# Output sums in two float32r passes, and thirteen heads split inside the last DeltaNet step

### What does this kernel compute?

```python
def _gated_rmsnorm(o, gate, gain):
    y = o * lax.rsqrt(jnp.mean(o * o, axis=-1, keepdims=True) + NORM_EPS)
    return y * gain.astype(jnp.float32) * jax.nn.silu(gate)

# HGRN2, 8 heads
o = _from_chunks(o_intra + jnp.moveaxis(o_inter, 0, 2))
o = _gated_rmsnorm(o, g.reshape(B, T, HG_HEADS, HG_DV), norm_gain)
return o.reshape(B, T, HG_HEADS * HG_DV).astype(h.dtype) @ w_out

# gated DeltaNet, 16 heads
o = _from_chunks(jnp.moveaxis(o, 0, 2))
o = _gated_rmsnorm(o, z.reshape(B, T, GD_V_HEADS, GD_DV), norm_gain)
return o.reshape(B, T, GD_VAL).astype(h.dtype) @ w_out
```

### What was edited?

In both recurrent stages the squares are split as well: ScalarE makes the high part by a copy, VectorE the low part by a subtraction, and two float32r matmuls with ones replace the fp32 one. In the DeltaNet step TensorE does five pieces ahead of the sums and one behind them (before: two and four, in the first step four and four), and ScalarE does the gammas ahead of the root. In the last DeltaNet step thirteen of the sixteen heads are split between the parts of the recurrence, and the first output tile takes the heads in that order. The tiles of the stage are laid out anew in SBUF, and the new semaphores and constants are left out here.

```diff
@@ -31,6 +31,7 @@
 GROUPS = 8
 VH = 16
 TAPS = 4
+EARLY = 13
 SUB = 32
 LANES = 32
 TILES = 2 * NT
...
@@ -116,25 +124,24 @@
         with ExitStack() as region:
             def part(name, shape, dt=f32):
                 return region.enter_context(nc.sbuf_tensor(name, shape, dt))
+            with nc.sbuf_tensor("go_lo", [P, VH, TOK], f32r) as go_lo:
+                pass
             gd_o = part("gd_o", [P, VH, TOK])
             with ExitStack() as inner:
-                def late(name, shape, dt=f32):
-                    return inner.enter_context(nc.sbuf_tensor(name, shape, dt))
-                go_lo_a = late("go_lo_a", [P, KD, TOK], f32r)
-                go_hi_b = late("go_hi_b", [P, KD, TOK], f32r)
-                go_lo_b = late("go_lo_b", [P, KD, TOK], f32r)
+                go_hi = inner.enter_context(nc.sbuf_tensor("go_hi", [P, EARLY, TOK], f32r))
+            at = part("at", [P, TILES, P])
+            diag = part("diag", [P, 2, SUB, LANES])
+            v_a = part("v_a", [P, 2, TOK])
+            g_bc = part("g_bc", [P, 2, TOK])
+            half_6 = part("half_6", [P, TILES, CH])
+            prod5 = part("prod5", [P, TILES, SUB])
             pre = part("pre", [P, LINE + TOK])
-            v_a = part("v_a", [P, 2, TOK])
+            spare = part("spare", [P, TOK])
             z_a = part("z_a", [P, 2, TOK])
             vt = part("vt", [P, 2, NT, P])
-            g_bc = part("g_bc", [P, 2, TOK])
             q_g = part("q_g", [P, 2, TOK])
             attn = part("attn", [P, TILES, P])
-            at = part("at", [P, TILES, P])
             inv_t = part("inv_t", [P, TILES, P])
-            prod5 = part("prod5", [P, TILES, SUB])
-            half_6 = part("half_6", [P, TILES, CH])
-            diag = part("diag", [P, 2, SUB, LANES])
             resid_v = part("resid_v", [P, 2, P])
             v_new = part("v_new", [P, 2, P])
             v_dec = part("v_dec", [P, 2, P])
...
@@ -375,14 +387,18 @@
         def late_root(i):
             return gd_o[:, (8, 9, 12, 13)[i - 4], :]
 
-        class Halves:
-
-            def __init__(self, a, b):
-                self.a, self.b = a, b
+        head_order = [*range(7), *range(8, 14), 14, 7, 15]
+
+        class Highs:
 
             def __getitem__(self, at):
-                k = at[1]
-                return self.a[:, k, :] if k < KD else self.b[:, k - KD, :]
+                i = head_order.index(at[1])
+                return go_hi[:, i, :] if i < EARLY else h_hi[:, i - EARLY, :]
+
+        class Lows:
+
+            def __getitem__(self, at):
+                return go_lo[:, at[1], :]
 
         block = ctx.enter_context(nc.Block())
 
@@ -640,6 +656,8 @@
                     if chain:
                         act.wait_ge(o_made, j)
                         nc.scalar.activation(osq[:], bank[2][:], ACT.Square).then_inc(o_squared, 1)
+                        act.wait_ge(o_squared, j)
+                        nc.scalar.activation(osq_high[:], osq[:], ACT.Copy).then_inc(o_high, 1)
                     if gemm:
                         split(ahead(u, 6))
                     if chain:
@@ -785,6 +803,9 @@
                         act.wait_ge(og_made, 2 * g + e + 1)
                         wait(act, og_ready, 2 * (g - 1) + e + 1)
                         nc.scalar.activation(y[:, e, :], bank[(7, 2)[e]][:], ACT.Square).then_inc(og_squared, 1)
+                    for e in range(2):
+                        act.wait_ge(og_squared, 2 * g + e + 1)
+                        copy(y_high[:, e, :], y[:, e, :]).then_inc(og_high, 1)
 
                 def out_root(g):
                     for e in range(2):
@@ -821,8 +842,8 @@
                     out_square(g)
                     query_square(j)
                     act.preload_act_table_set("natural_log_exp_and_others")
+                    gammas(j)
                     out_root(g)
-                    gammas(j)
                     if g == 0:
                         key_root(4)
                         key_root(5)
@@ -851,26 +872,39 @@
                         key_diag(6)
                         key_diag(7)
 
+                def head_high(i):
+                    k = head_order[i]
+                    act.wait_ge(og_ready, 2 * (k % KD) + k // KD + 1)
+                    if i >= EARLY:
+                        act.wait_ge(unit_used, u0 + z_unit(GROUPS - 1, 1) + 1)
+                    copy(Highs()[:, k, :], gd_o[:, k, :]).then_inc(go_split, 1)
+
                 def last_step(j):
                     g = j - 1
                     n0 = q_unit(j)
                     part_of(n0 + 3)
+                    act.wait_ge(qg_ready, VH)
                     new_value(g, 0)
+                    for i in range(4):
+                        head_high(i)
                     gate_silu_out(g - 1, 1)
                     new_value(g, 1)
+                    for i in range(4, 9):
+                        head_high(i)
                     new_value(g, 2)
                     part_of(n0 + 4)
                     gate_silu_out(g, 0)
+                    for i in range(9, EARLY):
+                        head_high(i)
                     new_value(g, 3)
                     out_square(g)
                     gate_silu_out(g, 1)
                     act.preload_act_table_set("natural_log_exp_and_others")
                     out_root(g)
+                    head_high(EARLY)
+                    head_high(EARLY + 1)
+                    head_high(EARLY + 2)
                     part_of(n0 + 5)
-                    for k in range(VH):
-                        act.wait_ge(og_ready, VH)
-                        dst = h_hi[:, k, :] if k < KD else go_hi_b[:, k - KD, :]
-                        copy(dst, gd_o[:, k, :]).then_inc(go_hi, 1)
 
                 act.wait_ge(ab_loaded, N_GD)
                 part_of(5)
@@ -1082,6 +1116,10 @@
                         split(ahead(u, 5))
                         dve.wait_ge(neg_ready, j + 1)
                         TT(k_cen[:], key[:], e_neg[:], ALU.mult).then_inc(k_cen_ready, 1)
+                    if chain:
+                        dve.wait_ge(o_high, j)
+                        TT(osq_low[:], osq[:], osq_high[:].bitcast(f32), ALU.subtract).then_inc(o_low, 1)
+                    if gemm:
                         split(ahead(u, 6))
                     if chain:
                         dve.wait_ge(o_root, j)
@@ -1267,6 +1305,11 @@
                             dve.wait_ge(mem_ready, 6 * g + 2 * t + e - 1)
                             STT(out=mem[:, e, (t + 1) % 2, :], in0=mem[:, e, t % 2, :], scalar=tab[:, 4, t, h:h + 1],
                                 in1=bank[3 + e][:, 0:P], op0=ALU.mult, op1=ALU.add).then_inc(mem_ready, 1)
+
+                def out_low(g):
+                    for e in range(2):
+                        dve.wait_ge(og_high, 2 * g + e + 1)
+                        TT(y_low[:, e, :], y[:, e, :], y_high[:, e, :].bitcast(f32), ALU.subtract).then_inc(og_low, 1)
 
                 def out_norm(g):
                     for e in range(2):
@@ -1328,6 +1371,7 @@
                     query(j, (2, 3))
                     log_gamma(j, 0)
                     log_gamma(j, 1)
+                    out_low(g)
                     value_drain(j, 0)
                     value(j, 0, (0, 1, 2))
                     out_norm(g)
@@ -1350,6 +1394,11 @@
                     lo(n0 + 7)
                     out_gate(g, 0)
 
+                def head_low(i):
+                    k = head_order[i]
+                    dve.wait_ge(go_split, i + 1)
+                    TT(Lows()[:, k, :], gd_o[:, k, :], Highs()[:, k, :].bitcast(f32), ALU.subtract).then_inc(go_ready, 1)
+
                 def last_step(j):
                     g = j - 1
                     n0 = q_unit(j)
@@ -1360,23 +1409,30 @@
                     residual(g, 1)
                     out_gate(g - 1, 1)
                     value_decay(g, 1)
+                    head_low(0)
                     memory(g, 1)
+                    head_low(1)
                     residual(g, 2)
+                    head_low(2)
+                    head_low(3)
                     value_decay(g, 2)
                     gate_out(g, 0)
                     memory(g, 2)
+                    head_low(4)
                     residual(g, 3)
                     lo(n0 + 4)
+                    for i in range(5, 9):
+                        head_low(i)
                     gate_out(g, 1)
+                    out_low(g)
+                    for i in range(9, EARLY):
+                        head_low(i)
                     out_norm(g)
                     out_gate(g, 0)
                     out_gate(g, 1)
+                    for i in range(EARLY, VH):
+                        head_low(i)
                     lo(n0 + 5)
-                    dve.wait_ge(og_ready, VH)
-                    for k in range(VH):
-                        dve.wait_ge(go_hi, k + 1)
```

(57 more changed lines are left out.)

### What does the profiler show before the change?

The page is one execution under the profiler, slowest core; times in us unless marked ns, Lnnn a source line. Parts: engine busy times, 40 slices in busy tenths (PEclk is TensorE's granted clock), DMA queues, the critical chain, the costliest instruction groups (busy, mean ns, idle before and its releaser), DMA issues.

```text
span 2403.9 us, 31383 instructions
## 1 busy us (share of the span) xinstructions
PE 2289.0 (95%) x11126; PEld 1860.9 (77%) x11126; DVE 1299.1 (54%) x1587; ACT 957.5 (40%) x1321; POOL 431.4 (18%) x331
## 2 busy tenths in 40 slices
PE   8999998999999999999999997699999899999997
PEld 7888886788778888878888875577778777888885
DVE  5454436666364544365544358867766635554433
ACT  5232334555443233343233336254544533323332
POOL 2121102111121111011211021126311102121100
PEclk9999999999999999999999999899999999999999
DMA  5332332222223323323323322112222121332231
GB/s 162 101 94 87 91 104 65 84 70 72 77 70 97 104 84 90 98 79 105 103 89 86 96 82 64 62 53 62 63 79 62 53 88 61 105 98 94 84 97 64
DMA packets 68587, 203.15 MB, mean 85 GB/s; under 512 B 8320, under 2 KB 12544, under 8 KB 68512
## 3 DMA queue, kind: packets, MB, share of 16 engines
q1 hardware_dynamic: 68512, 202.13, 27.9%
HBM read 199.94 MB, written 2.16 MB: 84 GB/s over the span
## 4 chain that ended last, share of the span: by engine, by line
PE 88%; DVE 8%; ACT 3%; issue 1%; DMA 0%; SPq 0%; DVEq 0%; ACTq 0%
PE bank L1632 72%; PE bank L1840 8%; DVE resid L959 1%; DVE y L954 1%; DVE up L1145 1%; DVE h_lo L944 1%; PE bank L2001 1%; DVE attn L1227 1%; PE bank L1980 1%; DVE w_lo L940 1%; DVE gate L1145 1%; PE bank L1987 0%; PE bank L1801 0%; DVE gd_o L1208 0%; DVE sq L1205 0%
## 5 line engine op out<-in xcount | busy, mean ns | idle before, releaser
L940 DVE TENSOR_TENSOR w_lo<-raw,w_hi 128x1024 fp32r<-128x1024 f32 x405 | 587.3, 1467 | 478.4 <-ACT w_hi L520 478.3
L1632 PE MATMUL bank<-h_hi,w_hi 128*128 128x512 f32 x1760 | 702.2, 399 | 46.0 <-DVE h_lo L944 31.9
L1632 PE MATMUL bank<-h_hi,w_lo 128*128 128x512 f32 x1760 | 691.6, 393 | 0.0
L1632 PE MATMUL bank<-h_lo,w_hi 128*128 128x512 f32 x1696 | 665.5, 392 | 0.0
L520 ACT ACTIVATE w_hi<-raw 128x1024 fp32r<-128x1024 f32 x405 | 426.6, 1056 | 548.2 <-PE bank L1632 528.1
L1632 PEld LDWEIGHTS bank<-h_hi,w_hi 128*128 128x128 f32 x1760 | 334.8, 190 | 126.3 <-issue 33.2
L1632 PEld LDWEIGHTS bank<-h_hi,w_lo 128*128 128x128 f32 x1760 | 334.1, 190 | 71.4
L1632 PEld LDWEIGHTS bank<-h_lo,w_hi 128*128 128x128 f32 x1696 | 322.5, 190 | 69.0 <-issue 3.1
L1499 POOL TENSOR_TENSOR y<-y,up 128x512 f32<-128x512 f32 x88 | 173.9, 1976 | 746.0 <-DVE up L983 671.2
L1632 PE MATMUL bank<-act_hi,w_hi 128*128 128x512 f32 x704 | 277.4, 394 | 0.0
L1632 PE MATMUL bank<-act_hi,w_lo 128*128 128x512 f32 x704 | 276.0, 392 | 0.0
(11 more groups left out here) (266 smaller groups left out, 2306.1 us busy)
## 6 DMA issues: line engine op xcount, KB each, us to landing
raw<-in_ffn_in SPq DMA_DIRECT2D x172, 512.0 KB, 3.6
raw<-in_gd_in SPq DMA_DIRECT2D x49, 512.0 KB, 3.5
raw<-in_ffn_out SPq DMA_DIRECT2D x64, 384.0 KB, 3.1
raw<-in_ffn_out SPq DMA_DIRECT2D x64, 320.0 KB, 2.9
raw<-in_hg_in SPq DMA_DIRECT2D x32, 512.0 KB, 3.5
raw<-in_gd_out SPq DMA_DIRECT2D x16, 512.0 KB, 3.7
raw<-in_hg_out SPq DMA_DIRECT2D x8, 512.0 KB, 3.5
g_bc<-g_rows SPq DMA_DIRECT2D x8, 512.0 KB, 5.4
```

What stands on the lines that cost most here:

```text
L940: nc.vector.tensor_tensor(w_lo[:, r, :], raw[:, r, :], w_hi[:, r, :].bitcast(f32), ALU.subtract).then_inc(lo_split, 1)
L1632: ins = nc.tensor.matmul(dst, w, moving[ml][:, k, :], start=first and n == 0 and (wl, ml) == (0, 0), stop=last and n == len(ks) - 1 and wl ...
```

### How fast was the old version?

| what | before |
|---|---|
| median of 3 runs | 2401.44 us (2400.67 to 2409.67) |
| the profiled execution, its own time | 2405.82 us |
| its span in the trace | 2403.9 us |
| TensorE (PE) busy | 2289.0 us, 95% of the span |
| VectorE (DVE) busy | 1299.1 us, 54% |
| ScalarE (ACT) busy | 957.5 us, 40% |
| GpSimd (POOL) busy | 431.4 us, 18% |
| fp32 output sums, HGRN2 (L1808) | 16 records, first at 439.4 us, last at 627.9 us |
| fp32 output sums, DeltaNet (L2008) | 32 records, first at 1570.5 us, last at 1916.7 us |

### What was expected?

TensorE was taken to bound both recurrent stages. From 2401.4 us, less 8 at the stage's end, less 1 in HGRN2, plus 7.5 for six DeltaNet steps, came 2400 us, range 2390 to 2410.

### Did it help?

The edit cost 0.71% of the run time.

The changed kernel takes 2424.13 us in the median of 4 runs (2420.38 to 2428.29), against 2402.86 us before: a ratio of 1.0071 with a 95% interval of 1.0048 to 1.0094, so it is slower by 0.7%: clear of the noise, though less than 2%. Its four runs order by the granted TensorE clock: 2420.38 us at a mean of 0.974, 2422.94 and 2425.32 at 0.973, 2428.29 at 0.971. The profiled one is the fastest of them, which is why the spans lie only 14.6 us apart (2403.9 and 2418.5).

A forecast was written before the change was run, and what follows sets the result against it.

The forecast's parts named there:

- The fp32 sums were forecast to save 0.78 us in a step: Middle DeltaNet step: four float32r passes take about 0.92 us where two fp32 sums hold TensorE about 1.7, saving 0.78.
- Two subtractions on VectorE, and the copies and gammas on ScalarE: DeltaNet step: subtractions of 0.61 us each, and ScalarE equally late, delay output norm and query sum by about 1.25 us.
- Six steps at 1.25 us: DeltaNet stage: six steps each lose 1.25 us to the later query sum, costing 7.5 us in all.
- In the first step nothing was counted: First DeltaNet step: it has other waits, so no gain or loss was counted.
- At the end of the stage 8 us: Before the output projection: early head splits fill TensorE's 7.29 us idle time and avoid a slow start, gaining 8 us.
- HGRN2 was forecast to save 1 us: HGRN2 sums: about 0.4 us saved in each of eight steps, less waits for a copy and subtraction, 1 us in all.
- The way to slower that was named: DeltaNet: norm slips 2.5 us in seven steps, early head copies delay the last recurrence 3 us: 2413 us; slower, chance 0.10.

### Why was the prediction wrong?

The change was forecast to make no difference, 2400 us; the kernel took 2424 us against 2403. The main cause: in each DeltaNet step TensorE stands idle before the query sum (the sum for the next heads' queries) for 2.6 us, where it was 0.6 in the middle steps, and behind six of these seven waits its granted clock falls, to a mean of 0.50 to 0.64 over 4 us, so that the matmuls there run at half their speed for some microseconds. With the changed kernel's order left as it is, and only two more pieces of the projection put into that wait, it was 0.8 us, the clock stayed full, and the kernel took 2396.2 us: 0.4% under the kernel before, where the change as it stands is 0.7% above it.

- *The fp32 sums were forecast to save 0.78 us in a step.* Right: two sums held TensorE for 1.71 us before, and the four float32r passes hold it for 0.92.
- *Two subtractions on VectorE, and the copies and gammas on ScalarE, were forecast to delay the output norm and the query sum by about 1.25 us, so that the saving turns into wait.* Right in size, and VectorE did run without a gap from the log gammas to the norm. From the start of the last attention matmuls to the query sum it is 9.7 us after (1789.34 to 1799.07) and 8.5 us before (1773.69 to 1782.20), while TensorE's own work in between shrank by 0.8; the wait grew by 2.03 us (0.56 to 2.59). It left out that the sums themselves stand three pieces later, which keeps the wait from getting much shorter: with ScalarE's and VectorE's part of that chain shortened the wait fell only to 2.0 us (2412.6 us in all), as ScalarE then waited 0.63 us for the sums.
- *Six steps at 1.25 us, 7.5 us in all, were taken as the whole price.* This step failed: it priced the longer wait by its length and left out the granted clock behind it. From the first query sum to the last the steps took 25.1 us longer. In a middle step the wait, less the saving, explains 1.25 of the 2.6 us lost (46.96 to 49.56). The rest is the clock: 4 us behind the query sum at a mean of 0.64 lose 4 x 0.36 = 1.4 us. Over the six stretches between the query sums, their length times the missing clock (1 less the granted clock, from two digits) gives 18.6 us after and 3.8 before, so about 15 of the 25.1 us. The price of the clock is also seen without the change: when the kernel before did two pieces fewer ahead of the query sum, which brought new waits into each step, steps with the same waits took 54.05 us at a clock of 1.00 and 58.31 at 0.91.
- *In the first step nothing was counted.* This failed too: the stretch behind its query sum grew from 62.0 to 69.3 us. The change takes two of the eight pieces from ahead of that query sum, which now waits 2.7 us where no wait was, and their 1.85 us of work stand behind it. The rest of the growth is 3.7 us more of idle time further on (1.9 of them a new wait for the transposed values) and the clock, 0.57 in the first 4 us where it was 1.00.
- *At the end of the stage 8 us were forecast as gained.* Right: 8.6 us, from the start of the last output sums to the end of the first output tile. With the DeltaNet sums alone put back to fp32, at their old places, the kernel took 2395.3 us, 0.5% under the kernel before.
- *HGRN2 was forecast to save 1 us.* It saved none: four middle steps took 113.3 us before and after, the second pass of a sum starting 0.53 us behind the first (0.23 where nothing is waited for), and the last head's output was ready 0.1 us later.
- *The way to slower that was named* put 2.5 us more of slip into each step and a delay by the early head copies. Neither was there: the norm slipped as forecast, and the head copies cost the last step nothing (39.31 us from the last query sum to the last output sums, before and after).

The two parts of the loss stand apart in one more run: with the two-pass sums at the old places (two pieces ahead, four behind) the kernel took 2405.5 us. With fp32 sums at those places it took 2395.3, so the longer chain costs about 11 us at the old places by the ratios to the kernel before, and the new places, with ScalarE's gammas ahead of the root, about 18 more. At the old places the idle time of a later step is 2.0 us, 1.7 of it in one wait at the sums, and the clock held in four steps of seven; at the new places it is 2.6 us in one wait, and the clock fell in six of seven.

The Trainium skill, "TensorE: Matmul & The Clock Gate", section "HAM oscillation — how this bites in real kernels", describes a loop in which the wait of each pass re-throttles TensorE, so that each pass starts cold, and restructures the loop so that the work stays dense. The traces agree in the main: 0.50 to 0.64 behind the wait in six steps of seven, and 1.00 in all seven once two pieces filled it. The Trainium skill, "FP8 and Floating Point Precision", section "TensorE Precision Notes", counts four passes for true fp32; the trace agrees, with 1.71/2 = 0.86 us for a sum against 0.23 for a float32r pass.

What stays open: how much of the step's loss at the new places would remain at a full clock was not tried by itself, as the two pieces that restored the clock also filled the wait. With the norm moved earlier (waits of 2.0 us) two steps took 49.0 us each, one at 1.00 and one at 0.97; the one at full clock waited 1.2 us more for a value later in the step. So a slow clock can be hidden where another wait follows, and the 15 us are an account from the clock's rows, not a difference of two kernels. TensorE's busy time in the same six stretches comes to a like figure: it grew by 11.3 us (289.15 to 300.41), although the shorter sums take off 4.7 (6 x 0.78) and the two moved pieces add only 1.85, which leaves about 14 for the clock. Why the clock fell behind some waits and not behind others of the same length stays open too.

### What carries over to other kernels?

A shorter instruction on the engine that sets the pace can gain nothing, or lose, if its input chain gets longer, as here: compare the chain from the last producer to the next consumer with the work that the engine has to fill it, and move independent work into the gap in the same change. Price an idle stretch of TensorE by its length and by the granted clock behind it; here the second was the larger part by the account of the clock's rows. When pieces are moved about, follow what each of them feeds, as doing two pieces behind the query sum instead of ahead of it cost the kernel before 61 us.

### What did the runs show of the hardware that was not expected?

- The length of a wait did not by itself tell whether the clock fell. In the 4 us behind a wait of 2.6 us before the query sum it fell to 0.50 to 0.64 in six steps and stayed at 1.00 in the seventh. Behind 2.4 us, in the kernel before with two pieces fewer ahead of the query sum, it fell in one step of five; behind 2.0 us, with the norm moved earlier, in four of seven; behind 1.7 us, at the two-pass sums in their old places, in two of five; behind 0.7 to 0.9 us, with two pieces put into the wait, in none of seven.
- Once it fell it stayed at 0.50 to 0.51 for another 4 us or more in two of the changed kernel's steps.
- The four runs of the changed kernel order by the mean clock (2420.38 us at 0.974, 2428.29 at 0.971). Those with the two-pass sums at the old places do not: 2402.61 us at 0.981, 2404.15 at 0.984.
